# Key norms of a delta rule taken from 16 rows instead of 128, and the keys' rate factor moved to ScalarE

## The chip, the cores and the metric

The kernel runs on one core of one Trainium2 chip. The metric is the device time of one execution in microseconds (us); three executions of the kernel before took 2286.2, 2286.87 and 2287.71 us, so its time is the median, 2286.87 us.

## The reference, cut to what matters

Two transformer blocks are computed for 256 tokens of width 2048. The change lies in the first block, in the preparation of its time mixer (a delta rule with 16 heads of 64 channels). Of the reference these lines matter:

```python
a = jax.nn.sigmoid(a0 + za @ a_up)                                   # rate
kk = hs(k * k_k)                                                     # (tokens, 16 heads, 64)
kk = kk / jnp.maximum(jnp.linalg.norm(kk, axis=-1, keepdims=True), 1e-12)
k = k * (1.0 + (a - 1.0) * k_a)                                      # the keys' rate factor
y = wkv7_scan(r_h, decay, k_h, v_h, -kk, kk * a_h)
```

Each head of each token has one norm: 16 x 256 values in all. The rate factor `1 + (a - 1) k_a` can also be written `k_a a + (1 - k_a)`.

## The kernel before, in words

Channels lie on the partitions and tokens along the free axis. The 1024 channels of the mixer are eight tiles (`HM` = 8) of 128 partitions, so one tile holds two heads, and an array such as `kk`, `zk`, `ga`, `tmp1` or `tmp2` is 128 x 2048 elements.

The input projection runs as six groups, `split_kr(1)` to `split_kr(6)` (line 832), each of four units j = 0 to 3. A unit is a 128 x 2048 piece of the weights, loaded into the second half of `ring`. ScalarE copies its high part away (`high1`, line 1606, recorded as L1527), VectorE leaves the low part in its place (`low1`, line 2199, recorded as L2205), and TensorE does 48 products with it (recorded as L673). The places for high parts are few: `high_free` (line 291) says up to which unit TensorE must have come (semaphore `w_used`) before ScalarE may write the next one. So TensorE's end of a unit releases a copy on ScalarE, that releases a subtraction on VectorE, and that releases a later unit on TensorE.

Between the groups TensorE does four sets of products for the delta rule, each by `heads` (line 853, recorded as L856): eight products with fp32 operands into the four PSUM banks 4 to 7. In order: after `split_kr(2)` the decay, after `split_kr(3)` the sums of squares of the keys over each head (a matrix of ones by head, `headones`, so that each of the 64 rows of a head gets its sum), after `split_kr(4)` the rate (`a0`), after `split_kr(5)` the sums of r k r_k by head. All engines run their instructions in the written order, and the delta rule's steps are written between the `high1` and `low1` calls:

- ScalarE: line 1652 the squares, line 1658 the square root of all four banks into `tmp1`, line 1661 and 1663 exponentials, line 1667 the sigmoids of the rate into `ga`, then `high1(5, 2, 3)`.
- VectorE: lines 2253 to 2262 the maximum, four reciprocals of 128 x 512 each with `low1` calls between them, the product `kk * tmp1`; lines 2267 to 2269 the first part of `AR`; lines 2275 to 2282 the rate factor (eight `tensor_scalar`, L2277), its product with `zk` (L2279) and r k r_k (L2281), which the fourth set of products waits for.
- GpSimd is idle in this stage; it later computes `bonus` (line 3011).

SyncE issues the weight loads and is not touched.

Of the kernel before, what the change touches and what calls it, by code (L numbers as in the profile page):

```python
# [14 lines left out]
ALU = mybir.AluOpType  # L15
ACT = mybir.ActivationFunctionType
# [3 lines left out]
T = 256  # L20
# [9 lines left out]
HM = RW // P  # L30
C = 64
# [62 lines left out]
COL = {}  # L94
for _t, _rows in enumerate(ROWS):
# [6 lines left out]

SIGNALS = """
    w_used const_loaded zeroed rows_loaded norm_turned waup_loaded gup_loaded y_ready x_loaded sum_step
    out_stored w_low x_low rms_placed side_turned z_copied x1_low in_low head_sums wa_ready kk_squared head_acts
    rkr_ready bk_ready bk_copied bk_turned ar_ready score_masked score_copied bk_taken score_ready dt_ready d_ready d_added
    dt_turned f_ready f_masked df_ready corner_ready corner_placed shifted v_turned v_placed at_placed s_placed0 s_placed1
    zc_ready zc_copied u_ready u_placed0 u_placed1 s_ready pool_ready y_copied gate_copied yn_ready yn_turned
# [13 lines left out]
def build(nc, inp, consts, out):  # L122
# [12 lines left out]
    def r32(ap, early=False):  # L135

        end = ap.offset + sum((n - 1) * step for step, n in list(ap.ap)[1:])
        known = places[ap.tensor.name]
        if ap.tensor.name == "arena":
            known = known[-EARLY:] if early else known[:-EARLY]  # L140
        for c, n, t in known:
            if c <= ap.offset and end < c + n:
                return bass.AP(tensor=t, offset=ap.offset - c, ap=[[n, P]] + [list(d) for d in ap.ap][1:])

    def high_of(ap, early=False):

        return r32(ap, early).bitcast(F32)
# [6 lines left out]
    pcol = sbuf("pcol", [P, 2 * P])  # L154
    small = sbuf("small", [P, 128])
# [4 lines left out]
    R32_AT = [(WIDE_AT, 8640), (0, XH_AT + KT * T + 16)]  # L160

    Z_AT = 16 * (T + 1)
    GA_AT, A_AT = 27 * (T + 1) + 3 * 2048, 27 * (T + 1) + 5 * 2048
    SWL_AT = 25088
    R32_AT += [(SWL_AT, NA - SWL_AT)]
    R32_AT += [(at // 8 * 8, n + 8) for at, n in ((Z_AT, 2048), (GA_AT, 2048))]
    EARLY = 2
    arena = sbuf("arena", [P, NA], *R32_AT)
    PS = ctx.enter_context(nc.psum_tensor("PS", [P, 8, 512], F32))

    S = {n: ctx.enter_context(nc.semaphore(n)) for n in SIGNALS.split()}

    def con(name):
        at, n = CONST_AT[name]
        return cst[:, at:at + n]

    def col(name, i=0):
        return pcol[:, COL[name] + i:COL[name] + i + 1]
# [19 lines left out]
    def along(ap, n):  # L198

        return ap.unsqueeze(len(ap.shape)).broadcast_to(list(ap.shape) + [n])  # L200

    def woven(ap):

        return ap.rearrange("p (h i) -> p i h", h=2)
# [15 lines left out]
    ident, tri, eye64 = con("ident"), con("tri"), con("eye64")  # L220
# [23 lines left out]
    HALF = [LO, HI]  # L244
# [48 lines left out]
        return 0 if u < 2 else 4 if u < 4 else u + 2 if 4 < u < 16 else 5 if u == 4 else u + 3  # L293

    omu = small[:, 8:32]
    VM = area(AR_AT + 4096, HM, T)

    INV = (2, 3, 0, 1)
# [165 lines left out]
    def used(n, i=None, per=2, unit=4):  # L464

        v = 4 * n + unit
        return v if i is None else i * (4 * per) + v
# [183 lines left out]
    def _(pe):  # L651
# [156 lines left out]
        def narrow_fold():  # L808

            pe.wait_ge(S["n1_dve"], 8)  # L810
            pe.matmul(PS[0:32, 6, 0:T], ROWFOLD, ROWSUM, start=True, stop=True).then_inc(S["side_turned"], 1)
# [20 lines left out]
        def split_kr(n):  # L832

            if n > N_KRV:
                pe.wait_ge(S["z_copied"], n)
            for j in range(4):
                if n == N_KRV and j < 2:
                    pe.wait_ge(S["x1_low"], j + 1)
                if n == N_KRV and j == 1:
                    rows_turned()  # L840
                    narrow_fold()
                u = 4 * (n - N_KRV) + j
                pe.wait_ge(S["in_low"], u + 1)
                h, k0 = j // 2, j % 2 * 8
                wh, wl = (a.rearrange("p (k n) -> p k n", k=8) for a in (high_at(u), unit_at(1, j)))
                for f in range(2):
                    for k in range(8):
                        c = slice(f * P, (f + 1) * P)
                        mm = three(pair[n % 2][:, f, h * T:(h + 1) * T], (wh[:, k, c], wl[:, k, c]),
                                   (woven(XH1[j % 2][:, k, :]), woven(XL1[j % 2][:, k, :])), k0 + k == 0, k0 + k == KT - 1, True)  # L850
                mm.then_inc(S["w_used"], 1)

        def heads(lhs, rhs):

            for m in range(HM):
                mm = pe.matmul(PS[:, 4 + m // 2, m % 2 * T:(m % 2 + 1) * T], lhs(m), rhs(m), start=True, stop=True)  # L856
            mm.then_inc(S["head_sums"], 1)
# [4 lines left out]
        pe.wait_ge(S["wa_ready"], 2)  # L862
        heads(lambda m: waup[LO, m * P:(m + 1) * P], lambda m: Z[LO, 24, 1:ZW])
        split_kr(3)
        pe.wait_ge(S["kk_squared"], 1)
        pe.wait_ge(S["head_acts"], 1)
        heads(lambda m: con("headones"), lambda m: tmp2[:, m, :])
        split_kr(4)
        pe.wait_ge(S["head_acts"], 2)
        heads(lambda m: waup[HI, m * P:(m + 1) * P], lambda m: Z[HI, 24, 1:ZW])  # L870
        split_kr(5)
        pe.wait_ge(S["rkr_ready"], 1)
# [2 lines left out]
        split_kr(6)  # L875

        pe.wait_ge(S["bk_ready"], 1)
        pe.wait_ge(S["head_acts"], 5)
        for g in range(2 * (NCH - 1)):
            c, m0 = g // 2, g % 2 * 4  # L880
            if g >= 4:
# [635 lines left out]
    def _(act):  # L1517
# [88 lines left out]
        def high1(n, *js):  # L1606

            for j in js:
                u = 4 * (n - N_KRV) + j
                act.wait_ge(S[f"w_loaded{j}"], 16 * n)  # L1610
                if high_free(u):
                    act.wait_ge(S["w_used"], high_free(u))
                copy(r32(high_at(u), True), unit_at(1, j)).then_inc(S["in_high"], 1)
# [8 lines left out]
        def head_sigmoids(dst, bias):  # L1622
            for m in range(HM):
                ins = act.activation(dst[:, m, :], PS[:, 4 + m // 2, m % 2 * T:(m % 2 + 1) * T], ACT.Sigmoid, bias=col(bias, m))
            ins.then_inc(S["head_acts"], 1)
# [24 lines left out]
        high1(3, 3)  # L1650
        for m in range(HM):
            ins = act.activation(tmp2[:, m, :], zk[:, m, :], ACT.Square, scale=col("k_k", m))
        ins.then_inc(S["kk_squared"], 1)
        high1(4, 0, 1)
        z_out(3)
        high1(4, 2)
        act.wait_ge(S["head_sums"], 2)
        act.activation(tmp1.rearrange("p m t -> p (m t)"), banks4, ACT.Sqrt).then_inc(S["head_acts"], 1)
        high1(4, 3)
        act.wait_ge(S["lc_ready"], 1)  # L1660
        link(act.activation(tmp2, lw, ACT.Exp, scale=KAPPA))
        high1(5, 0)
        act.activation(lw, lw, ACT.Exp, scale=-KAPPA).then_inc(S["head_acts"], 1)
        high1(5, 1)
        z_out(4)
        act.wait_ge(S["head_sums"], 3)
        head_sigmoids(ga, "a0")
        high1(5, 2, 3)
        high1(6, 0, 1)
        act.wait_ge(S["head_sums"], 4)  # L1670
        z_out(5)
        high1(6, 2)
        act.wait_ge(S["ar_ready"], 1)
# [413 lines left out]
    def _(v):  # L2087
        steps = [0]

        def link(ins):  # L2090

            steps[0] += 1
            ins.then_inc(S["dve_step"], 1)
            v.wait_ge(S["dve_step"], steps[0])
# [104 lines left out]
        def low1(n, *js):  # L2199

            for j in js:
                u = 4 * (n - N_KRV) + j
                v.wait_ge(S["in_high"], u + 1)
                w = unit_at(1, j)
                v.tensor_tensor(r32(w), w, high_of(high_at(u), True), ALU.subtract).then_inc(S["in_low"], 1)  # L2205
# [11 lines left out]
        v.wait_ge(S["zeroed"], 3)  # L2217
        v.wait_ge(S["z_copied"], 1)
        v.tensor_scalar(omu, pcol[:, mu:mu + 24], -1.0, 1.0, ALU.mult, ALU.add)
        by = woven(RB1).unsqueeze(1).broadcast_to([P, 2, P, 2])  # L2220
        v.tensor_tensor(Z[:, 24:26, 1:ZW].rearrange("p b (i h) -> p b i h", h=2),
                        half(0)[:, 0:2, :].rearrange("p b (h i) -> p b i h", h=2), by, ALU.mult)
# [22 lines left out]
        for m in range(HM):  # L2245
            ins = v.tensor_tensor_scan(lw[:, m, :], con("keep"), lw[:, m, :], 0.0, ALU.mult, ALU.add)
        ins.then_inc(S["lc_ready"], 1)
        low1(4, 0, 1, 2)

        def reciprocals(m0, n):  # L2250
            return v.reciprocal(tmp1[:, m0:m0 + n], tmp1[:, m0:m0 + n])

        v.wait_ge(S["head_acts"], 2)
        link(v.tensor_scalar(tmp1, tmp1, 1e-12, None, ALU.max))
        reciprocals(0, 2)
        low1(4, 3)
        reciprocals(2, 2)
        low1(5, 0)
        reciprocals(4, 2)
        low1(5, 1)  # L2260
        link(reciprocals(6, 2))
        link(v.tensor_tensor(kk, kk, tmp1, ALU.mult))

        v.wait_ge(S["head_acts"], 3)
        lwc, kkc = (a.rearrange("p m (c j) -> p (m c) j", c=NCH) for a in (lw, kk))
# [6 lines left out]
        link(shift(0, VM))  # L2272
        low1(5, 3)

        v.wait_ge(S["head_acts"], 4)
        for m in range(HM):
            ins = v.tensor_scalar(tmp1[:, m, :], ga[:, m, :], 1.0, col("k_a", m), ALU.subtract, ALU.mult)  # L2277
        link(ins)
        link(v.scalar_tensor_tensor(zk, tmp1, 1.0, zk, ALU.add, ALU.mult))  # L2279
        for m in range(HM):  # L2280
            ins = v.scalar_tensor_tensor(tmp1[:, m, :], zr[:, m, :], col("r_k", m), zk[:, m, :], ALU.mult, ALU.mult)  # L2281
        ins.then_inc(S["rkr_ready"], 1)
# [706 lines left out]
    def _(pool):  # L2989
        steps = [0]  # L2990

        def link(ins):
            steps[0] += 1
            ins.then_inc(S["pool_step"], 1)
            pool.wait_ge(S["pool_step"], steps[0])
# [6 lines left out]
        pool.memset(Z[:, 0:16, 0:1], 0.0).then_inc(S["zeroed"], 1)  # L3002
        load_rows(pool, 1, "side_loaded")

        pool.wait_ge(S["w_used"], used(N_KRV + 3))
        for b in PB:
            pool.memset(b[:, 0:16], 0.0)
        link(pool.memset(ZP[:, :, 0:16], 0.0))
        pool.wait_ge(S["shifted"], 3)
        pool.wait_ge(S["head_acts"], 5)  # L3010
        for m in range(HM):
            ins = pool.tensor_tensor(bonus[:, m, :], kk[:, m, :], zv[:, m, :], ALU.mult)
        link(ins)
# [90 lines left out]
```

## Time and profile before

| what | us |
|---|---|
| median of the three runs shown | 2286.87 |
| span of the profiled execution, from its first to its last instruction | 2284.1 |
| time of the median outside that span | 2.8 |
| TensorE busy in the span | 2262.9 |
| VectorE busy | 1453.5 |
| ScalarE busy | 981.0 |
| GpSimd busy | 169.3 |

The granted clock of TensorE is 0.999 of full speed over the span, which is its level of 2.4 GHz. The stage that the change touches lies between 26 and 176 us of the span. A row of a timeline gives the start in us, the length in us, the engine, the line, the operation with its output and input, how many instructions were merged (x8), and in brackets how long the engine was idle before and what released it. Lengths of neighbouring instructions overlap a little, as the engines pipeline them. PEld is TensorE's weight load.

### The profile page before, as it was taken

Reading aid. Unit: us, or ns where it says so; the run is one execution under the profiler, and the core shown is the slowest. Engines: PE = TensorE matmul, PEld = TensorE weight load, DVE = VectorE, ACT = ScalarE, POOL = GpSimd, SP = SyncE. Lnnn points to the kernel's source line nnn. Section 1 sums busy time; section 2 is a strip of 40 time slices with the busy share of each in tenths; the row PEclk is TensorE's granted clock in tenths of the full one; section 3 lists DMA queues with packets and bytes.
Section 4 is the critical chain, followed back from the end, with each engine's and each line's share of the span. In section 5 each row is a group of like instructions: output and inputs, shape, how many; then the busy total and the mean of one; then the engine's idle time right before and its main releaser. Section 6 shows DMA issues by size and latency. Waiting matters only on the chain.

```text
span 2284.1 us, 34500 instructions
## 1 busy us (share of the span) xinstructions
PE 2262.9 (99%) x15676; PEld 2054.8 (90%) x15676; DVE 1453.5 (64%) x1214; ACT 981.0 (43%) x931; POOL 169.3 (7%) x136
## 2 busy tenths in 40 slices
PE   9999999999999999999999999999999999999999
PEld 8998988998988988988889999888998998999898
DVE  6699676664665665665558559686655665565564
ACT  5653355433333333344544364475343433433442
POOL 1004110110110110110000000100000000011000
PEclk9999999999999999999999999999999999999999
DMA  8553166656665656666556655345555655665644
GB/s 252 174 163 90 34 238 199 207 192 211 194 215 190 212 193 205 200 231 209 175 179 190 190 183 151 117 142 184 193 194 199 224 187 184 221 211 176 227 160 147
DMA packets 335306, 425.06 MB, mean 186 GB/s; under 512 B 4521, under 2 KB 249625, under 8 KB 334777
## 3 DMA queue, kind: packets, MB, share of 16 engines
q1 hardware_dynamic: 333465, 418.50, 56.2%
q0 software_dynamic: 1552, 4.23, 0.6%
q8 instruction: 123, 2.02, 0.4%
q14 instruction: 22, 0.18, 0.0%
q10 hardware_dynamic: 144, 0.13, 0.0%
HBM read 420.75 MB, written 2.10 MB: 185 GB/s over the span
## 4 chain that ended last, share of the span: by engine, by line
PE 94%; DVE 5%; ACT 1%; issue 0%; DMA 0%; DVEq 0%; SPq 0%; ACTq 0%
PE PS L673 51%; PE PS L719 23%; PE PS L721 11%; PE PS L937 1%; DVE ring_r L2205 1%; PE PS L718 1%; PE PS L738 1%; PE PS L1129 1%; PE PS L856 0%; PE PS L1200 0%; ACT arena_r L1527 0%; PE PS L1010 0%; PE PS L1065 0%; PE PS L1057 0%; PE PS L1319 0%
## 5 line engine op out<-in xcount | busy, mean ns | idle before, releaser
L1527 ACT ACTIVATE arena_r<-ring 128x2048 fp32r<-128x2048 f32 (+1 forms) x394 | 689.9, 1759 | 934.2 <-PE PS L673 536.1
L2147 DVE TENSOR_TENSOR ring_r<-ring,arena_r 128x2048 fp32r<-128x2048 f32 x316 | 721.5, 2290 | 489.9 <-ACT arena_r L1527 489.9
L719 PE MATMUL PS<-arena_r,arena_r 128*128 128x512 f32 x2432 | 789.7, 382 | 0.0
L673 PE MATMUL PS<-arena_r,arena_r 128*128 128x512 f32 (+2 forms) x2128 | 707.6, 346 | 0.9 <-DVE actT_r L2138 0.7
L721 PE MATMUL PS<-arena_r,ring_r 128*128 128x256 f32 x2280 | 621.5, 273 | 0.0
L673 PE MATMUL PS<-ring_r,arena_r 128*128 128x512 f32 (+1 forms) x1504 | 523.3, 361 | 1.2 <-DVE ring_r L2205 1.2
L719 PEld LDWEIGHTS PS<-arena_r,arena_r 128*128 128x128 f32 x2432 | 449.1, 189 | 56.2
L673 PE MATMUL PS<-arena_r,actT_r 128*128 128x512 f32 (+1 forms) x1184 | 442.1, 373 | 0.0
L721 PEld LDWEIGHTS PS<-arena_r,ring_r 128*128 128x128 f32 x2280 | 437.4, 192 | 4.0
L673 PEld LDWEIGHTS PS<-arena_r,arena_r 128*128 128x128 f32 (+1 forms) x2128 | 401.5, 189 | 42.9 <-issue 4.8
L673 PEld LDWEIGHTS PS<-ring_r,arena_r 128*128 128x128 f32 x1504 | 277.4, 190 | 35.7 <-issue 3.1
L673 PEld LDWEIGHTS PS<-arena_r,actT_r 128*128 128x128 f32 x1184 | 224.0, 189 | 30.0
L673 PE MATMUL PS<-actT_r,arena_r 128*128 128x256 f32 (+1 forms) x656 | 180.4, 275 | 0.0
L673 PE MATMUL PS<-arena_r,ring_r 128*128 128x256 f32 x640 | 176.0, 275 | 0.0
L673 PE MATMUL PS<-ring_r,actT_r 128*128 128x256 f32 x832 | 143.3, 278 | 1.6 <-DVE ring_r L2205 1.6
L673 PE MATMUL PS<-ring_r,ring_r 128*128 128x256 f32 x512 | 140.8, 275 | 0.0
L673 PEld LDWEIGHTS PS<-ring_r,actT_r 128*128 128x128 f32 x832 | 126.4, 192 | 4.2 <-DVE ring_r L2205 2.1
L673 PEld LDWEIGHTS PS<-actT_r,arena_r 128*128 128x128 f32 (+1 forms) x656 | 124.9, 190 | 0.3 <-issue 0.2
L673 PEld LDWEIGHTS PS<-arena_r,ring_r 128*128 128x128 f32 x640 | 122.9, 192 | 0.0
L3036 POOL TENSOR_TENSOR arena_r<-arena,cst 128x1024 fp32r<-128x1024 f32 x16 | 62.0, 3876 | 612.9 <-DVE arena L2509 612.9
L2540 DVE TENSOR_TENSOR ring_r<-ring,arena_r 128x1024 fp32r<-128x1024 f32 x56 | 68.4, 1235 | 50.4 <-ACT arena_r L1527 50.3
L673 PEld LDWEIGHTS PS<-ring_r,ring_r 128*128 128x128 f32 x512 | 98.3, 192 | 0.0
(381 smaller groups left out, 1639.1 us busy)
## 6 DMA issues: line engine op xcount, KB each, us to landing
ring<-in_w_ffn_up SPq DMA_DIRECT2D x32, 2048.0 KB, 9.4
ring<-in_w_ffn_down SPq DMA_DIRECT2D x32, 2048.0 KB, 7.9
ring<-in_w_in SPq DMA_DIRECT2D x22, 2048.0 KB, 8.2
ring<-in_w_gate SPq DMA_DIRECT2D x22, 2048.0 KB, 8.2
ring<-in_w_up SPq DMA_DIRECT2D x22, 2048.0 KB, 8.2
ring<-in_w_in SPq DMA_DIRECT2D x32, 1024.0 KB, 5.4
ring<-in_w_out SPq DMA_DIRECT2D x16, 2048.0 KB, 8.8
ring<-in_w_down SPq DMA_DIRECT2D x12, 2048.0 KB, 8.1
```

Of the source, the lines that this page charges most:

```text
L673: mm = pe.matmul(dst, r32(w, early)[rows], r32(x, early)[rows], start=first and q == 0, stop=last and q == 2)
L718: pe.matmul(dst[:, 0:T], r32(wl[:, k, c]), r32(high), start=False, stop=False)
L719: mm = pe.matmul(dst, r32(wh[:, k, c]), r32(beside(high, low)), start=x == 0, stop=x == KT - 1)
L721: mm = pe.matmul(dst[:, 0:T], r32(wl[:, k, c]), r32(high), start=False, stop=False)
L738: mm = pe.transpose(PS[:, 8 - banks + j % banks, q * T + t * P:q * T + (t + 1) * P], xs[:, t, k * P:(k + 1) * P], ident)
L937: mm = pe.matmul(PS[h, bank, at:at + C], lhs(h, m, c, e), rhs(h, m, c, e), start=True, stop=True)
L1129: mm = pe.matmul(PS[:, 4 + t, :], pT[:, k, t * P:(t + 1) * P], pproj[:, c, k, :], start=(k == 0), stop=(k == 1))
L1527: return act.activation(dst, src, ACT.Copy, scale=scale)
L2147: v.tensor_tensor(r32(u), u, high_of(high_home(n, i, j)), ALU.subtract).then_inc(S["w_low"], counts(units, j))
L2205: v.tensor_tensor(r32(w), w, high_of(high_at(u), True), ALU.subtract).then_inc(S["in_low"], 1)
L2540: v.tensor_tensor(r32(u), u, high_of(HIH[q % 4]), ALU.subtract).then_inc(S["w_low"], 1)
L3036: pool.tensor_tensor(r32(XD[:, 4 * c:4 * c + 4]), RQ[c % 2], one, ALU.mult).then_inc(S["ffn1_high"], 1)
```

## The change

- TensorE: `norm_sums` takes the place of the second `heads` set. The eight products accumulate in one bank, with the one-hot matrix `pick` as weights, so that row h and row 32 + h (h = 0 to 15) hold the sum of squares of head h: 48 rows x 256 tokens. It also waits until GpSimd has made `pick` and `spread`.
- ScalarE takes the square root of 48 x 256 instead of 128 x 2048, before `high1(4, 2)` instead of after it.
- VectorE takes maximum and reciprocal on 48 x 256, rounds the result to fp32r, and leaves in the rows 32 to 47 what the rounding lost.
- TensorE: `norm_spread`, inside `split_kr(4)` ahead of its last unit, multiplies by the one-hot `spread` (eight fp32r products with 48 rows of weights, 256 columns each) and so brings each norm's inverse to the 64 rows of its head, in banks 4 to 7.
- VectorE multiplies `kk` by these banks, straight from PSUM, after `low1(5, 0)`. The third set, `heads` for the rate, now waits for that product (`kk_norms` 4), as it writes the same banks.
- ScalarE makes the rate factor: eight Identity activations with scale `k_a` and bias `oka` = 1 - k_a, behind the sigmoids and ahead of `high1(5, 2)`. VectorE's eight `tensor_scalar` go, and its product with `zk` becomes a plain one.
- GpSimd makes `pick` (five memsets) and `spread` (two products with 1024 elements in a row, on 32 and on 16 partitions) once TensorE is done with the narrow projection.

```diff
@@ build
+    oka = small[:, 100:108]
+    NORM, NSPLIT = tmp1[0:48, 0, :], area(NORM_AT, T)
+    spread, pick = r32(area(AR_AT, 16, C), True), area(AR_AT + 1040, 62)
@@ TensorE
+                if n == N_KRV + 3 and j == 3:
+                    norm_spread()
+        def norm_sums():
+            for m in range(HM):
+                mm = pe.matmul(PS[0:48, 4, 0:T], pick[:, 14 - 2 * m:62 - 2 * m], tmp2[:, m, :],
+                               start=m == 0, stop=m == HM - 1)
+            mm.then_inc(S["head_sums"], 1)
+        def norm_spread():
+            pe.wait_ge(S["kk_norms"], 3)
+            for m in range(HM):
+                mm = pe.matmul(PS[:, 4 + m // 2, m % 2 * T:(m % 2 + 1) * T],
+                               spread[0:48, 2 * m:2 * m + 2, :].rearrange("p a b -> p (a b)"), r32(NSPLIT, True)[0:48], start=True, stop=True)
+            mm.then_inc(S["head_sums"], 1)
-        pe.wait_ge(S["kk_squared"], 1)
+        pe.wait_ge(S["kk_norms"], 2)
         pe.wait_ge(S["head_acts"], 1)
-        heads(lambda m: con("headones"), lambda m: tmp2[:, m, :])
+        norm_sums()
         split_kr(4)
-        pe.wait_ge(S["head_acts"], 2)
+        pe.wait_ge(S["kk_norms"], 4)
         heads(lambda m: waup[HI, m * P:(m + 1) * P], lambda m: Z[HI, 24, 1:ZW])
@@ ScalarE
-        high1(4, 2)
         act.wait_ge(S["head_sums"], 2)
-        act.activation(tmp1.rearrange("p m t -> p (m t)"), banks4, ACT.Sqrt).then_inc(S["head_acts"], 1)
-        high1(4, 3)
+        act.activation(NORM, PS[0:48, 4, 0:T], ACT.Sqrt).then_inc(S["head_acts"], 1)
+        high1(4, 2, 3)
...
-        act.wait_ge(S["head_sums"], 3)
+        act.wait_ge(S["head_sums"], 4)
         head_sigmoids(ga, "a0")
+        act.wait_ge(S["head_acts"], 4)
+        for m in range(HM):
+            ins = act.activation(tmp1[:, m, :], ga[:, m, :], ACT.Identity, scale=col("k_a", m), bias=oka[:, m:m + 1])
+        ins.then_inc(S["head_acts"], 1)
         high1(5, 2, 3)
@@ VectorE
+        v.tensor_scalar(oka, pcol[:, COL["k_a"]:COL["k_a"] + HM], -1.0, 1.0, ALU.mult, ALU.add)
...
-        low1(4, 0, 1, 2)
-        def reciprocals(m0, n):
-            return v.reciprocal(tmp1[:, m0:m0 + n], tmp1[:, m0:m0 + n])
+        low1(4, 0, 1)
         v.wait_ge(S["head_acts"], 2)
-        link(v.tensor_scalar(tmp1, tmp1, 1e-12, None, ALU.max))
-        reciprocals(0, 2)
-        low1(4, 3)
-        reciprocals(2, 2)
+        link(v.tensor_scalar(NORM, NORM, 1e-12, None, ALU.max))
+        link(v.reciprocal(NORM, NORM))
+        link(v.tensor_copy(r32(NSPLIT, True)[0:48], NORM))
+        v.tensor_tensor(r32(NSPLIT, True)[32:48], NORM[32:48], high_of(NSPLIT, True)[32:48], ALU.subtract)\
+            .then_inc(S["kk_norms"], 1)
+        low1(4, 2, 3)
         low1(5, 0)
-        reciprocals(4, 2)
+        v.wait_ge(S["head_sums"], 3)
+        v.tensor_tensor(kk.rearrange("p m t -> p (m t)"), kk.rearrange("p m t -> p (m t)"),
+                        PS[:, 4:8, :].rearrange("p b n -> p (b n)"), ALU.mult).then_inc(S["kk_norms"], 1)
         low1(5, 1)
-        link(reciprocals(6, 2))
-        link(v.tensor_tensor(kk, kk, tmp1, ALU.mult))
+        v.wait_ge(S["kk_norms"], 4)
...
-        v.wait_ge(S["head_acts"], 4)
-        for m in range(HM):
-            ins = v.tensor_scalar(tmp1[:, m, :], ga[:, m, :], 1.0, col("k_a", m), ALU.subtract, ALU.mult)
-        link(ins)
-        link(v.scalar_tensor_tensor(zk, tmp1, 1.0, zk, ALU.add, ALU.mult))
+        v.wait_ge(S["head_acts"], 5)
+        link(v.tensor_tensor(zk, tmp1, zk, ALU.mult))
@@ GpSimd
+        pool.wait_ge(S["w_used"], used(N_WAG))
+        link(pool.memset(pick, 0.0))
+        for e in range(2):
+            for at in (14, 46):
+                ins = pool.memset(pick[HALF[e], at + e:at + e + 1], 1.0)
+        link(ins)
+        for rows in (slice(0, 32), slice(32, 48)):
+            one_hot = along(ident[rows, rows.start:rows.start + 16], C)
+            ins = pool.tensor_tensor(spread[rows], one_hot, one_hot, ALU.mult)
+        ins.then_inc(S["kk_norms"], 1)
         pool.wait_ge(S["w_used"], used(N_KRV + 3))
```

The counts that later steps wait for move with it (`head_sums` and `head_acts` by one), and four more views of the arena are declared for fp32r.

## Rows read from the trace of the kernel before

**Rows 1.** The page, part 1: busy time of each engine, whole span.

```profile
PE 2262.9 (99%) x15676; PEld 2054.8 (90%) x15676; DVE 1453.5 (64%) x1214; ACT 981.0 (43%) x931; POOL 169.3 (7%) x136
```

**Rows 2.** The chain that ended last, in order of time: start, length, what.

```profile
34.23 37.72 PE PS L673 x336
...
116.90 1.92 ACT actT_r L1527
...
145.81 3.27 DVE arena L2281 x8
149.13 3.73 PE PS L856 x16
```

**Rows 3.** Waits of weight loads, 125 to 150 and 150 to 176 us: total, times, longest.

```profile
PEld PS L856 <- DVE arena L2281: 1.5, 1, 1.5
...
PEld PS L673 <- DVE ring_r L2205: 0.7, 1, 0.7
```

**Rows 4.** Timeline of TensorE, the sets of products and one unit of group 5.

```profile
97.07 3.63 PE L856 MATMUL PS<-arena,cst 128*128 128x256 f32 x16
...
122.07 3.29 PE L856 MATMUL PS<-arena,xs 64*128 64x256 f32 x14
...
136.88 0.49 PE L673 MATMUL PS<-ring_r,actT_r 128*128 128x256 f32 x2 [0.18 <-DVE ring_r L2205]
...
149.13 3.73 PE L856 MATMUL PS<-arena,cst 128*128 128x256 f32 x16 [1.26 <-DVE arena L2281]
```

**Rows 5.** Timeline of VectorE between 100 and 180 us.

```profile
106.58 3.35 DVE L2251 RECIPROCAL arena<-arena 128x512 f32<-128x512 f32 x1
...
118.84 2.29 DVE L2205 TENSOR_TENSOR ring_r<-ring,actT_r 128x2048 fp32r<-128x2048 f32 x1 [3.50 <-ACT actT_r L1527]
...
129.83 2.29 DVE L2262 TENSOR_TENSOR arena<-arena 128x2048 f32<-128x2048 f32 x1
...
134.54 2.28 DVE L2205 TENSOR_TENSOR ring_r<-ring,actT_r 128x2048 fp32r<-128x2048 f32 x1
...
141.26 2.19 DVE L2277 TENSOR_SCALAR arena<-arena,pcol 128x256 f32<-128x256 f32 x8
...
178.86 0.69 DVE L2323 TENSOR_TENSOR arena<-PS,cst 128x512 f32<-128x512 f32 x1 [0.90 <-PE PS L898]
```

**Rows 6.** Timeline of ScalarE between 80 and 135 us.

```profile
80.30 3.32 ACT L1527 ACTIVATE arena<-arena,pcol 128x256 f32<-128x256 f32 x8
...
102.11 1.28 ACT L1658 ACT_TABLE_LOAD   x1
...
122.23 1.91 ACT L1527 ACTIVATE actT_r<-ring 128x2048 fp32r<-128x2048 f32 x1 [1.62 <-PE PS L673]
...
128.37 3.03 ACT L1624 ACTIVATE arena<-PS,pcol 128x256 f32<-128x256 f32 x8
131.44 1.92 ACT L1527 ACTIVATE actT_r<-ring 128x2048 fp32r<-128x2048 f32 x1
```

**Rows 7.** GpSimd beside VectorE: its products (min/median/max ns), then single rows of both.

```profile
L3012 POOL TENSOR_TENSOR arena<-arena x8: 635/817/2689, 183.2 to 190.3; 128x256 f32<-128x256 f32 x8
...
185.58 2.72 DVE L2205 TENSOR_TENSOR ring_r<-ring,actT_r 128x2048 fp32r<-128x2048 f32 x1
...
432.34 3.87 POOL L3036 TENSOR_TENSOR arena_r<-arena,cst 128x1024 fp32r<-128x1024 f32 x1 [107.24 <-DVE arena L2509]
...
432.18 2.28 DVE L2147 TENSOR_TENSOR ring_r<-ring,arena_r 128x2048 fp32r<-128x2048 f32 x1
...
122.20 0.16 POOL L3007 MEMSET xs<- 128x16 f32 x2 [113.84 <-PE PS L673]
```

**Rows 8.** The start of the projection: TensorE's narrow part, then two subtractions of VectorE.

```profile
24.69 1.93 PE L805 MATMUL PS<-actT,arena 128*32 128x256 f32 x32
...
35.72 2.29 DVE L2205 TENSOR_TENSOR ring_r<-ring,actT_r 128x2048 fp32r<-128x2048 f32 x1 [2.43 <-ACT actT_r L1527]
...
45.77 2.29 DVE L2205 TENSOR_TENSOR ring_r<-ring,arena_r 128x2048 fp32r<-128x2048 f32 x1 [4.39 <-ACT arena_r L1527]
```

More of the change, by code:

```diff
@@ L104 @@
     w_used const_loaded zeroed rows_loaded norm_turned waup_loaded gup_loaded y_ready x_loaded sum_step
-    out_stored w_low x_low rms_placed side_turned z_copied x1_low in_low head_sums wa_ready kk_squared head_acts
+    out_stored w_low x_low rms_placed side_turned z_copied x1_low in_low head_sums wa_ready kk_norms head_acts
     rkr_ready bk_ready bk_copied bk_turned ar_ready score_masked score_copied bk_taken score_ready dt_ready d_ready d_added
@@ L165, in build @@
     R32_AT += [(SWL_AT, NA - SWL_AT)]
-    R32_AT += [(at // 8 * 8, n + 8) for at, n in ((Z_AT, 2048), (GA_AT, 2048))]
-    EARLY = 2
+    NORM_AT = 27 * (T + 1) + T
+    R32_AT += [(at // 8 * 8, n + 8) for at, n in ((Z_AT, 2048), (GA_AT, 2048), (NORM_AT, T),
+                                                         (27 * (T + 1) + 5 * 2048, 1024))]
+    EARLY = 4
     arena = sbuf("arena", [P, NA], *R32_AT)
@@ L877, in _ @@
         pe.wait_ge(S["bk_ready"], 1)
-        pe.wait_ge(S["head_acts"], 5)
+        pe.wait_ge(S["head_acts"], 6)
         for g in range(2 * (NCH - 1)):
@@ L1652, in _ @@
             ins = act.activation(tmp2[:, m, :], zk[:, m, :], ACT.Square, scale=col("k_k", m))
-        ins.then_inc(S["kk_squared"], 1)
+        ins.then_inc(S["kk_norms"], 1)
         high1(4, 0, 1)
         z_out(3)
-        high1(4, 2)
         act.wait_ge(S["head_sums"], 2)
-        act.activation(tmp1.rearrange("p m t -> p (m t)"), banks4, ACT.Sqrt).then_inc(S["head_acts"], 1)
-        high1(4, 3)
+        act.activation(NORM, PS[0:48, 4, 0:T], ACT.Sqrt).then_inc(S["head_acts"], 1)
+        high1(4, 2, 3)
         act.wait_ge(S["lc_ready"], 1)
@@ L1665, in _ @@
         z_out(4)
-        act.wait_ge(S["head_sums"], 3)
+        act.wait_ge(S["head_sums"], 4)
         head_sigmoids(ga, "a0")
+        act.wait_ge(S["head_acts"], 4)
+        for m in range(HM):
+            ins = act.activation(tmp1[:, m, :], ga[:, m, :], ACT.Identity, scale=col("k_a", m), bias=oka[:, m:m + 1])
+        ins.then_inc(S["head_acts"], 1)
         high1(5, 2, 3)
         high1(6, 0, 1)
-        act.wait_ge(S["head_sums"], 4)
+        act.wait_ge(S["head_sums"], 5)
         z_out(5)
@@ L3003, in _ @@
         load_rows(pool, 1, "side_loaded")
+        pool.wait_ge(S["w_used"], used(N_WAG))
[7 more added lines that the diff above has]
+            ins = pool.tensor_tensor(spread[rows], one_hot, one_hot, ALU.mult)
+        ins.then_inc(S["kk_norms"], 1)
         pool.wait_ge(S["w_used"], used(N_KRV + 3))
@@ L3009, in _ @@
         pool.wait_ge(S["shifted"], 3)
-        pool.wait_ge(S["head_acts"], 5)
+        pool.wait_ge(S["head_acts"], 6)
         for m in range(HM):
```

## The prediction, made before the changed kernel ran

> **What bounds the kernel now.** I read the page first: TensorE is busy for 2262.9 of the 2284.1 us of the span [rows 1], so a change in the other engines can only give back what TensorE idles in its stage, and whatever is added to TensorE is paid in full. Then the chain of work that ended last: from 34 to 117 us it is nothing but TensorE's products [rows 2], so the square root, the reciprocals and the rest of the delta rule's preparation lie beside them. From 116.9 to 149.1 us the chain leaves TensorE and runs through a copy of ScalarE and then through VectorE without a break, down to the eight steps of L2281, which release the fourth set of products (L856 at 149.13) [rows 2]. VectorE is late there. What that costs is in the waits: the weight loads of that set waited 1.5 us, and 0.7 us are lost once more in group 6 [rows 3]. Group 5 has one more wait, 0.18 us at its third unit [rows 4]. That is all that a lighter VectorE could give back: under 2 us.
>
> Two figures serve throughout. A unit of the projection is 48 products, and 336 took 37.72 us [rows 2]: 0.1123 us each, 5.39 us a unit. A set of eight fp32 products is 16 records and 3.63 to 3.73 us [rows 4].
>
> **The change part by part.** *GpSimd's one-hot matrices.* They start when the narrow part ends, 24.69 + 1.93 = 26.6 us [rows 8], on an engine that idles until 122 us [rows 7], and are wanted at 97 us [rows 4]. So their own length is free. Their price would be what they do to VectorE. The trace has both sides of that: VectorE's subtraction, 2.29 us elsewhere [rows 5], took 2.72 us while GpSimd ran products, and one of GpSimd's products, 635 ns at the least, took 2689 ns [rows 7]: its own time and nearly the whole subtraction. So each waits for an instruction of the other. The 1024-element product of L3036 started 0.16 us behind a subtraction of 2.28 us and took 3.87 us [rows 7]; if it waited until that one ended (434.4), 1.8 us were its own. With two products of about 1.8 to 2 us, alternating with the subtractions of group 1, the second unit's is late by 1.6 us and the third's by 2.5, and the fourth (35.72, after an idle time of 2.43 [rows 8]) starts as before. TensorE wants the third unit at 34.23 + 5.39 = 39.6 us, and it would be there at 35.8. I take nothing; the other end is a rival below. The Trainium skill has a rule for it, in "SBUF — State Buffer", section "Who interferes with whom": a VectorE instruction with two SBUF inputs and a GpSimd instruction that reads SBUF shut each other out for whole instructions. The trace agrees, with the 2689 ns above.
>
> *norm_sums.* Eight fp32 products of 256 columns as before, in 16 records. Output rows fall from 128 to 48, but the set with 64 rows of input took the same as the one with 128, so I take no change; from -0.3 to +0.1 us (the spread of the sets, 3.63 to 3.73, and weight loads that may be shorter).
>
> *Square root, maximum, reciprocal, split.* The root of 48 x 256 starts behind norm_sums, at 97.07 + 3.63 = 100.7 us; with a table load of 1.28 us [rows 6] and some 0.5 us of its own it ends by 102.5. On VectorE a 256-element step is 0.27 us (2.19 / 8) and the reciprocal half of 3.35 [rows 5]: some 2.8 us for the four steps, so the split is ready at 105.3. The spread wants it at 100.7 + 3 x 5.39 = 116.9. The third unit's copy, now behind the root, ends at 104.5, its subtraction at 107.6, and TensorE wants it at 111.5. No cost. VectorE loses four reciprocals (13.4 us) and most of the maximum; this goes into time in which it waits.
>
> *norm_spread.* Eight fp32r products of 256 columns, in TensorE's order ahead of the last unit of group 4: 8 x 0.1123 = 0.90 us, in full on the path. Bounds 0.8 and 1.86 us (if they ran at the pace of fp32, 3.73 / 16 each).
>
> *The product with kk.* This is the first new wait. VectorE cannot take it before low1(5, 0), which starts at 118.84 because ScalarE's copy starts at 116.90, and that is released by TensorE's third unit, ahead of the spread, so unchanged [rows 2, 5]. It ends at 121.1; the product, 128 x 2048, runs 2.29 us as from SBUF (0.69 us for 512 columns from PSUM shows no surcharge [rows 5]; bounds 2.2 and 2.5) and ends at 123.4. Before, the rate's set started at 122.07 [rows 4]; TensorE is now ready for it at 122.07 + 0.90 = 122.97 and waits 0.43 us. Queued behind that wait is all of group 5.
>
> *The rate factor on ScalarE.* This is the second new wait, and the larger one. ScalarE's copy at 122.23 waited for TensorE's end of group 4 [rows 6]; it moves with the spread to 123.1. Behind it, in order, stand the copies out of PSUM, a table load, the sigmoids (128.37, now 129.3; the rate's set is done by 123.4 + 3.73 = 127.1, so it does not hold them) and, at 131.44, the copy of unit (5, 2) [rows 6], which now starts at 132.3 less the eight Identity steps. Eight such steps from SBUF with a per-partition scale took 3.32 us as a group [rows 6], some 3.2 from start to start; a bias may add to that; PSUM sources gave 3.03 with a bias. I take 3.2, bounds 2.9 and 4.0. So the copy runs from 135.5 to 137.5, and the subtraction low1(5, 2), which was at 134.54 [rows 5], ends at 139.8. TensorE had begun this unit at 136.88 [rows 4]; it is now ready for it at 123.4 + 3.73 + 2 x 5.39 = 137.9 and starts at 139.9: 2.0 us of waiting. VectorE, with the 2.19 us of L2277 gone [rows 5], stands idle meanwhile. The Trainium skill speaks against this step, in "ScalarE: Activation LUTs", section "Rules for kernel authors": adds and multiplies belong on VectorE. The trace agrees for this shape, 3.32 against 2.19 us, though here it is the place in ScalarE's queue that costs.
>
> *What the old wait becomes.* After low1(5, 2) at 139.8 VectorE has a shift, low1(5, 3), the product with zk and the eight steps of L2281: 2.2 + 2.2 + 2.3 + 3.3 = 10.0, ready at 149.9. TensorE is done with group 5 at 139.9 + 2 x 5.39 = 150.7. The old wait of 1.5 us [rows 3] is gone, and the fourth set starts at 150.7 instead of 149.13 [rows 4]. In group 6 copies and subtractions are released by TensorE's own units, so the 0.7 us there [rows 3] stay, and everything behind moves by the same amount.
>
> Sum: +0.90 (spread) +0.43 (wait for kk) +2.0 (wait for the third unit) -0.3 (the old wait there, 136.88 against 122.07 + 3.73 + 10.78) -1.5 (the old wait for L2281) = +1.5 us. The span would be 2285.6 us; with the 2.8 us outside it, 2288.4 us, which is 1.5 above the median. With the bounds (spread 0.8 to 1.86, kk 2.2 to 2.5, Identity 2.9 to 4.0, norm_sums -0.3 to +0.1) it is +0.8 to +3.3: 2287.7 to 2290.2 us.
>
> **The rivals.** *A: VectorE's time wins.* The waits for VectorE go and no new one comes: -0.3 -1.5 +0.9 = -0.9, so 2286.0 us. For it: VectorE did hold the fourth set, and loses over 15 us of work. Against it: the copy of unit (5, 2) followed the sigmoids without a gap, so the Identity group would have to take under 1.2 us instead of 3.2.
>
> *B: GpSimd holds VectorE in group 1 (the slower side).* If a one-hot product needs p us of its own and shuts the subtractions out, the fourth subtraction of group 1 ends at 27.6 + 2p + 6.7 instead of 38.0. Behind it VectorE has the shift of the narrow part, which ScalarE's next copies wait for, then low1(2, 0), done at 48.1 before and wanted at 34.23 + 3 x 5.39 = 50.4: 2.3 us of cover. With all 3.87 us of L3036 as p [rows 7], the delay is 4.0 and the loss 1.7 us: 2290.1 us. From p = 4.6 us on, the loss of 3.1 joins the 1.5 above and the kernel is over 0.2% slower (2291.5). For it: the mutual waiting in the rows. Against it: no row gives a 1024-element product over 3.9 us, and the split above gives it 1.8.
>
> *C: Identity changes ScalarE's tables.* A load of 1.28 us [rows 6] in front of the eight steps moves the third unit by as much: 2289.7 us. For it: three functions in this stage have one. Against it: the copies between them, with scales, have none. The Trainium skill ("ScalarE: Activation LUTs", section "Table sets: the hidden batching unit") says that identity is in every set; no run here shows Identity yet.
>
> *D: the change doesn't do what it says.* VectorE's time does fall, but its steps are not what TensorE waits for; that is my forecast already, in another form.
>
> **How the numbers follow.** 0.2% of the time, 4.6 us, is about what a measurement of this kernel can tell from no change. Forecast 0.66 (2287.7 to 2290.2), A 0.13, B 0.10 (0.04 of it over 0.2%), C 0.07, anything else 0.04, half of it on either side over 0.2%. The likeliest gives 2288.4 us. The range goes from A, 2286.0, to 2290.6, which takes in B and C in their lesser form. Faster 0.02, within 0.2% 0.92, slower 0.06.
>
> **What would show it.** Right: eight products of 0.9 us at 116.9 us; the rate's set at 123.4, released by VectorE's product; ScalarE's copy of unit (5, 2) near 135.5, straight behind the Identity group, and a wait of TensorE of about 2 us at that unit; no wait at the fourth set, near 150.7. Wrong: the third unit of group 5 waiting for nothing (A), a table load ahead of Identity (C), the first unit of group 2 waiting for VectorE and subtractions of 4 us beside GpSimd's products (B). If the fourth set starts within 0.5 us of 149.1, my reading of ScalarE's queue is wrong.

## The result, and the profile after

The changed kernel takes 2291.01 us (median of 21 runs, 2289.3 to 2293.92); the kernel before, beside it, 2286.33 us (21 runs, 2285.68 to 2289.48). The ratio is 1.0019, with a 95% interval from 1.0013 to 1.0024: slower by 4.7 us, 0.4 us above the end of the range that was given. The profiled execution took 2290.62 us, with a span of 2288.8 us against 2284.1 before.

The page's busy times, as in [rows 1]:

```profile
PE 2266.2 (99%) x15684; PEld 2056.5 (90%) x15684; DVE 1442.6 (63%) x1206; ACT 983.6 (43%) x939; POOL 175.9 (8%) x143
```

VectorE did lose 11 us of work (1453.5 before), and TensorE gained 3.3 us of busy time with only eight more products. That is the first sign: eight products of the spread are about 1 us, so the rest points at products that ran slower.

The timeline of TensorE after, the lines that answer to [rows 4] and the spread between them:

```profile
97.08 3.67 PE L863 MATMUL PS<-arena 128*48 128x256 f32 x16
...
116.95 1.21 PE L871 MATMUL PS<-arena_r,arena_r 48*128 48x256 f32 x8
...
123.65 3.72 PE L878 MATMUL PS<-arena,xs 64*128 64x256 f32 x16
...
141.26 0.49 PE L678 MATMUL PS<-ring_r,actT_r 128*128 128x256 f32 x2 [2.98 <-DVE ring_r L2230]
...
153.71 3.63 PE L878 MATMUL PS<-arena,cst 128*128 128x256 f32 x16
```

Set against [rows 4]: the rate's set starts 1.58 us later (123.65 against 122.07), the third unit of group 5 4.38 us later (141.26 against 136.88, after a wait of 2.98 us), the fourth set 4.58 us later (153.71 against 149.13). Of the 4.7 us of the whole span 4.58 are there at 153.71: the loss lies in this stage and hardly anything is added behind it.

ScalarE's timeline ahead of that wait, as in [rows 6]:

```profile
123.82 1.91 ACT L1549 ACTIVATE actT_r<-ring 128x2048 fp32r<-128x2048 f32 x1 [2.96 <-PE PS L678]
...
129.97 3.03 ACT L1646 ACTIVATE arena<-PS,pcol 128x256 f32<-128x256 f32 x8
133.04 4.05 ACT L1691 ACTIVATE arena<-arena,small,pcol 128x256 f32<-128x256 f32 x8
136.99 3.69 ACT L1549 ACTIVATE actT_r<-ring 128x2048 fp32r<-128x2048 f32 x2
```

The Identity group (L1691) stands between the sigmoids and the copy of unit (5, 2), and ScalarE does not idle between them. VectorE's answer, as in [rows 5]:

```profile
121.30 2.28 DVE L2285 TENSOR_TENSOR arena<-arena,PS 128x2048 f32<-128x2048 f32 x1
...
138.92 2.29 DVE L2230 TENSOR_TENSOR ring_r<-ring,actT_r 128x2048 fp32r<-128x2048 f32 x1 [8.48 <-ACT actT_r L1549]
```

VectorE, the engine that was made lighter, idles for 8.48 us in front of the subtraction that TensorE waits for.

The last piece is the granted clock of TensorE after that wait, from the busy times by stretch (stretch, length, busy time and instructions, clock as a share of 2.4 GHz, share of the DMA engines, GB/s):

```profile
141.00:142.00 1.00, 0.74 (x6) 1.00 1.07 382
142.00:143.00 1.00, 1.00 (x8) 0.63 0.90 302
143.00:144.00 1.00, 1.00 (x7) 0.50 0.00 0
144.00:145.00 1.00, 1.00 (x6) 0.50 0.00 0
145.00:146.00 1.00, 1.00 (x8) 0.66 0.00 0
146.00:147.00 1.00, 1.00 (x11) 1.00 0.07 16
```

Behind the idle time the clock falls to its lower level, 1.2 GHz, from about 142.3 to 145.7 us, and a stretch of 1 us holds 6 to 8 products instead of 11. The 96 products from 141.26 to the fourth set take 12.45 us; at 5.39 us a unit they would take 10.78. These 1.7 us are in no step of the prediction.

### The profile page after: what moved, and what is told of

The parts are those of the page before. It is cut to its first block, busy times and chain, and to the rows that moved or that the text cites. A ratio compares the mean times of both kernels' runs of the same rounds, so it can differ in the third digit from the quotient of the medians.

```text
span 2288.8 us, 34523 instructions
## 1 busy us (share of the span) xinstructions
PE 2266.2 (99%) x15684; PEld 2056.5 (90%) x15684; DVE 1442.6 (63%) x1206; ACT 983.6 (43%) x939; POOL 175.9 (8%) x143
## 4 chain that ended last, share of the span: by engine, by line
PE 95%; DVE 3%; ACT 1%; issue 0%; DVEq 0%; POOL 0%; ACTq 0%; POOLq 0%
PE PS L678 51%; PE PS L724 23%; PE PS L726 11%; PE PS L959 1%; PE PS L723 1%; DVE ring_r L2230 1%; PE PS L743 1%; PE PS L1151 1%; PE PS L1222 0%; ACT arena_r L1549 0%; PE PS L1032 0%; PE PS L1087 0%; PE PS L1079 0%; PE PS L878 0%; PE PS L1341 0%
```

## The experiments

The theory after the result: the Identity group, by its place in ScalarE's queue, makes TensorE wait for 3 us, and that wait also brings the clock down, which costs 1.7 us more. The rivals, by the numbers that the expectations use: 1, the norms' part costs most; 2, the loss comes later than this stage; 3, the wait alone costs and the clock does not matter. The times of all runs, each beside runs of the kernel before on the same chip (ratio with its 95% interval):

| kernel | us | before beside it | ratio |
|---|---|---|---|
| norms alone | 2287.84 | 2286.16 | 1.0008 (0.9999 to 1.0017) |
| rate factor alone, ahead of the copy | 2290.04 | 2285.76 | 1.0018 (1.0009 to 1.0027) |
| all, rate factor behind the copy | 2285.47 | 2286.16 | 0.9997 (0.9988 to 1.0006) |
| all, the wait filled | 2288.50 | 2286.16 | 1.0015 (1.0006 to 1.0024) |
| all, rate factor halved | 2286.78 | 2286.16 | 1.0003 (0.9994 to 1.0011) |
| rate factor alone, behind the copy | 2285.01 | 2285.76 | 0.9997 (0.9988 to 1.0006) |
| behind the copy, spread twice | 2287.03 | 2286.46 | 1.0003 (0.9994 to 1.0012) |
| behind the copy, one-hot products three times | 2290.93 | 2286.46 | 1.0015 (1.0006 to 1.0024) |

### One part at a time

The norms alone, the rate factor back on VectorE:

```diff
...
         head_sigmoids(ga, "a0")
-        act.wait_ge(S["head_acts"], 4)
-        for m in range(HM):
-            ins = act.activation(tmp1[:, m, :], ga[:, m, :], ACT.Identity, scale=col("k_a", m), bias=oka[:, m:m + 1])
-        ins.then_inc(S["head_acts"], 1)
         high1(5, 2, 3)
...
```

VectorE's eight steps for the factor and the product with `zk` are as in the kernel before again.

> The norms in 16 rows stay, the rate factor goes back to VectorE. Theory (the loss is ScalarE's Identity group ahead of the copy of unit (5, 2), first as a wait of 3 us and then as the lower clock behind that wait): the copy starts right behind the sigmoids at 133.0 us, TensorE does not wait at that unit, the clock stays at 2.4 GHz, the fourth set starts near 150.2 us (VectorE again late by 1.3 us there), so 2287.4 us, 1.0 over before. Rival 1 (the norms' part costs most: the spread, the wait for the product with kk, GpSimd's one-hot products): the time stays above 2290 us. Rival 2 (the loss comes later than 176 us): the fourth set is early, yet the time stays near 2291 us.

Measured: 2287.84 us. ScalarE's timeline, then TensorE's:

```profile
132.93 1.91 ACT L1548 ACTIVATE actT_r<-ring 128x2048 fp32r<-128x2048 f32 x1
...
150.39 3.73 PE L877 MATMUL PS<-arena,cst 128*128 128x256 f32 x16 [1.48 <-DVE arena L2301]
```

The copy of unit (5, 2) starts at 132.93 (expected 133.0), the wait at that unit is gone, and the fourth set starts at 150.39 (expected 150.2), again after a wait for VectorE. The norms' part thus costs 1.3 us at that point, out of the 4.58. Rival 1 falls. The time is 1.7 us over before (expected 1.0), with an interval that holds 1.

The rate factor alone, on the kernel before:

```diff
...
+        act.wait_ge(S["kk_squared"], 2)
+        act.wait_ge(S["head_acts"], 4)
+        for m in range(HM):
+            ins = act.activation(tmp1[:, m, :], ga[:, m, :], ACT.Identity, scale=col("k_a", m), bias=oka[:, m:m + 1])
+        ins.then_inc(S["head_acts"], 1)
         high1(5, 2, 3)
...
```

VectorE's eight `tensor_scalar` go, as in the change, and its product with `kk` now raises the signal that ScalarE waits for here.

> The kernel before with the rate factor alone moved to ScalarE, ahead of the copy of unit (5, 2); the norms stay in 128 rows. As it writes where the product with kk reads, it also waits for that product (132.1 us). Theory (wait and clock): Identity from 132.2 to 136.1 us, the copy to 138.1, the subtraction to 140.4, TensorE ready at 136.6 waits 3.8 us, the clock falls behind it, the fourth set starts near 152.9 us instead of 149.1, so about 2290.0 us. Rival 1 (the norms' part costs most): at most 2287 us. Rival 3 (no part for the clock): 2288.3 us.

Measured: 2290.04 us, 4.3 over before. TensorE's timeline and its clock by stretch:

```profile
140.60 0.80 PE L674 MATMUL PS<-ring_r,actT_r 128*128 128x256 f32 x2 [3.69 <-DVE ring_r L2211]
...
154.17 3.63 PE L857 MATMUL PS<-arena,cst 128*128 128x256 f32 x16
```

```profile
138.00:140.00 2.00, 0.00 (x0) 0.89 0.97 284
140.00:142.00 2.00, 1.40 (x6) 0.50 0.68 238
142.00:144.00 2.00, 2.00 (x12) 0.50 0.00 0
144.00:146.00 2.00, 2.00 (x11) 0.50 0.00 0
146.00:148.00 2.00, 2.00 (x18) 0.90 0.03 8
```

The wait is 3.69 us (expected 3.8). The clock is at 1.2 GHz from about 139.6 us, 1.0 us before the wait ends, to 146.4 us, twice as long as in the changed kernel. So the 96 products take 13.57 us, 2.8 more than 10.78, and the fourth set is at 154.17 (expected 152.9). This one move, without any of the norms' part, is nearly as dear as the whole change.

### The same work in another place

```diff
...
         head_sigmoids(ga, "a0")
+        high1(5, 2)
         act.wait_ge(S["head_acts"], 4)
         for m in range(HM):
             ins = act.activation(tmp1[:, m, :], ga[:, m, :], ACT.Identity, scale=col("k_a", m), bias=oka[:, m:m + 1])
         ins.then_inc(S["head_acts"], 1)
-        high1(5, 2, 3)
+        high1(5, 3)
...
```

> All of the change stays; the eight Identity steps only move behind the copy of unit (5, 2). Theory (the place in ScalarE's queue costs, by the wait and by the lower clock behind it): no wait at unit (5, 2), full clock, no wait at the fourth set, which starts near 148.9 us, so 2286.1 us, the same as before within 0.3 us. Rival 1 (the norms' part costs most): still above 2290 us. Rival 3 (the wait alone costs, 3.1 us, the clock's fall would come anyway): about 2287.9 us.

Measured: 2285.47 us. ScalarE's Identity group and TensorE's fourth set:

```profile
135.01 4.04 ACT L1692 ACTIVATE arena<-arena,small,pcol 128x256 f32<-128x256 f32 x8
...
149.01 3.63 PE L878 MATMUL PS<-arena,cst 128*128 128x256 f32 x16
```

```profile
140.00:142.00 2.00, 2.00 (x21) 1.00 1.00 332
142.00:144.00 2.00, 2.00 (x21) 1.00 0.48 166
```

The group is as long as before (4.04 us), the fourth set starts at 149.01 without a wait (expected 148.9, before 149.13), and the clock is full in this stage. The place in the queue is what cost, not the work. All of the change with this order takes what the kernel before takes.

The rate factor alone in that place, on the kernel before, whose norms stay in 128 rows:

```diff
...
-        high1(5, 2, 3)
+        high1(5, 2)
+        act.wait_ge(S["kk_squared"], 2)
+        act.wait_ge(S["head_acts"], 4)
+        for m in range(HM):
+            ins = act.activation(tmp1[:, m, :], ga[:, m, :], ACT.Identity, scale=col("k_a", m), bias=oka[:, m:m + 1])
+        ins.then_inc(S["head_acts"], 1)
+        high1(5, 3)
...
```

> The kernel before with the rate factor alone moved to ScalarE, but behind the copy of unit (5, 2). Theory: ScalarE has idle time there, VectorE loses 2.2 us ahead of the steps that release the fourth set, so the old wait of 1.5 us shrinks to nothing and the fourth set starts near 147.6 us: 2284.9 us, 1.4 under before. Rival (the copy of unit (5, 3), now behind the Identity steps, becomes late): that copy from 137.3 us, its subtraction to 141.5, wanted at 142.3; if it is late by over 1 us, no gain.

Measured: 2285.01 us against 2285.76 beside it. TensorE's timeline:

```profile
147.77 3.63 PE L857 MATMUL PS<-arena,cst 128*128 128x256 f32 x16
```

The old wait [rows 3] is gone and the fourth set starts 1.36 us earlier than before, as expected (147.6). It is the earliest of all kernels here; its ratio of 0.9997 still holds 1, so that it beats the kernel before is shown at this row and not in the time. Together with the 1.26 us that the norms alone cost there (150.39 against 149.13) it accounts for the 0.12 us by which all of the change in this order is early: the norms in 16 rows take back most of what the rate factor gives.

### The wait and the clock apart

TensorE is kept busy while it waits, with six fp32 products that nobody reads:

```diff
...
             for j in range(4):
+                if n == N_KRV + 4 and j == 2:
+                    pe.wait_ge(S["head_acts"], 4)
+                    for _ in range(6):
+                        pe.matmul(PS[:, 4, 0:T], con("headones"), con("levels")[:, 0:T], start=True, stop=True)
...
```

They write a bank that the sigmoids read, so they wait for the sigmoids (`head_acts` 4).

> The changed kernel with six fp32 products of no use (about 2.8 us) on TensorE ahead of the third unit of group 5, in the time in which it waits there; nothing else is touched. Theory (clock): the unit starts at 141.2 us as in the changed kernel, but at 2.4 GHz throughout, so its 96 products up to the fourth set take 10.8 us instead of 12.45 and the time falls by 1.7 us, to 2289.3 us. Rival (the wait costs by its length alone and the lower clock does not matter or comes anyway): 2291.0 us, or more.

Measured: 2288.50 us, 2.5 under the changed kernel and 2.3 over before. TensorE's timeline and one row of its clock:

```profile
123.90 3.72 PE L882 MATMUL PS<-arena,xs 64*128 64x256 f32 x16
...
138.37 2.75 PE L852 MATMUL PS<-cst 128*128 128x256 f32 x12
...
141.50 0.49 PE L678 MATMUL PS<-ring_r,actT_r 128*128 128x256 f32 x2 [0.38 <-DVE ring_r L2234]
...
152.32 3.63 PE L882 MATMUL PS<-arena,cst 128*128 128x256 f32 x16
```

```profile
142.00:144.00 2.00, 2.00 (x20) 1.00 0.50 173
```

The unit starts no earlier (141.50; this execution is 0.25 us later from the rate's set on, 123.90 against 123.65), the clock stays at 2.4 GHz, and the 96 products take 10.82 us instead of 12.45. Work added to the bound engine made this stage shorter. The lower clock is a cost of its own, 1.6 us in these rows. In the times it is less clear: the fastest runs are 1.6 us apart as well (2287.66 against 2289.3) and six of the eleven runs are under every run of the changed kernel, but the other five lie between 2290.76 and 2292.79, and the intervals of the two ratios overlap. What makes those five longer, and the rest of the 2.5 us between the medians, stays open.

Half of the cause: four Identity steps ahead of the copy, four behind it.

```diff
...
-        for m in range(HM):
+        for m in range(4):
             ins = act.activation(tmp1[:, m, :], ga[:, m, :], ACT.Identity, scale=col("k_a", m), bias=oka[:, m:m + 1])
+        high1(5, 2)
+        for m in range(4, HM):
+            ins = act.activation(tmp1[:, m, :], ga[:, m, :], ACT.Identity, scale=col("k_a", m), bias=oka[:, m:m + 1])
         ins.then_inc(S["head_acts"], 1)
-        high1(5, 2, 3)
+        high1(5, 3)
...
```

> The changed kernel with four of the eight Identity steps ahead of the copy of unit (5, 2) and four behind it: half of the cause. Theory (wait and clock): the copy starts 2.0 us earlier, TensorE waits 1.1 us instead of 3.1, which the clock outlasts (before, waits of 1.5 us stayed at 2.4 GHz), the fourth set starts near 150.0 us, so 2287.2 us: a fall of 3.8 us for 2.0 us less of waiting. Rival (each us of waiting costs one us): a fall of 2.0 us, to 2289.0 us.

Measured: 2286.78 us. TensorE's timeline and its clock after the wait:

```profile
139.36 0.49 PE L678 MATMUL PS<-ring_r,actT_r 128*128 128x256 f32 x2 [1.00 <-DVE ring_r L2233]
...
150.18 3.63 PE L878 MATMUL PS<-arena,cst 128*128 128x256 f32 x16
```

```profile
140.00:142.00 2.00, 2.00 (x20) 1.00 1.04 352
```

The wait falls from 2.98 to 1.00 us and the fourth set comes 3.53 us earlier (150.18 against 153.71): 2.0 us less of waiting gave back 3.5, since the clock stayed at 2.4 GHz behind 1.0 us. Together with the filled wait this settles the clock's part.

### Two prices

The spread issued twice, on the kernel with the Identity steps behind the copy:

```diff
...
-            for m in range(HM):
+            for m in [*range(HM), *range(HM)]:
...
```

> The kernel with the Identity steps behind the copy of unit (5, 2), and the spread's eight products issued twice, the second time over the first. The rate's set stands at 123.65 us there and in the changed kernel, 1.6 later than before, of which 0.9 was forecast for the spread. Theory (each product of the spread costs its own pace of 0.12 us on TensorE, the rest is the change-over between kinds of products and the wait for the product with kk): the rate's set moves by 8 x 0.12 = 0.9 us, as the kk product at 123.6 is then early, less the present wait there of 0.2: 0.7 us, to about 2286.2 us. Rival (the products themselves are slower than those of the projection, 1.15 to 1.3 us for eight): 1.0 to 1.2 us more, 2286.6 us.

TensorE's timeline:

```profile
116.94 2.17 PE L871 MATMUL PS<-arena_r,arena_r 48*128 48x256 f32 x16
124.59 3.72 PE L878 MATMUL PS<-arena,xs 64*128 64x256 f32 x16
```

Sixteen products take 2.17 us where eight take 1.21 (after): eight cost 0.96 us, 0.12 each, which is the theory's pace. But the rate's set comes 0.94 us later (124.59 against 123.65) and not 0.7: there was no wait for the product with `kk` that they could have used up. The time, 2287.03 us against 2286.46, is above both forecasts (2286.2 and 2286.6) and settles nothing: its interval and that of the kernel that it is built on overlap. The profiled execution, 2289.77 us, has a clock of 0.66 between 190 and 200 us, where that kernel has a full one: its lag behind that kernel is 0.76 us at 181.10 us and 4.1 us at 495 us, so it carries some 3 us that come later than the spread.

GpSimd's one-hot products issued three times each:

```diff
...
             one_hot = along(ident[rows, rows.start:rows.start + 16], C)
+            for _ in range(2):
+                link(pool.tensor_tensor(spread[rows], one_hot, one_hot, ALU.mult))
             ins = pool.tensor_tensor(spread[rows], one_hot, one_hot, ALU.mult)
...
```

> The kernel with the Identity steps behind the copy of unit (5, 2), and each of GpSimd's two one-hot products issued three times in a row. Theory (a GpSimd product of 1.8 us and a VectorE instruction with two SBUF inputs shut each other out, one for one): six products alternate with the three subtractions of group 1 and then with the shift of the narrow part, which ends near 46.8 instead of 41.3 us; of these 5.5 us the 2.3 us of cover ahead of group 2 are free, the rest, 3.2 us, shows as a wait of TensorE at its first unit: 2288.7 us, or 2290.4 if the clock falls behind that wait as in the changed kernel. Rival (GpSimd's products only slow the subtractions that they meet, and the rest of the time is free): 2285.5 us, no wait at group 2.

Measured: 2290.93 us against 2286.46. VectorE's timeline, TensorE's first unit of group 2, and the clock behind it:

```profile
39.25 1.86 DVE L2245 TENSOR_SCALAR small<-pcol 128x24 f32<-128x24 f32 x1
...
43.51 2.10 DVE L2254 TENSOR_TENSOR arena<-arena 32x256 f32<-32x256 f32 x1
...
53.74 0.77 PE L678 MATMUL PS<-ring_r,arena_r 128*128 128x256 f32 x2 [3.33 <-DVE ring_r L2231]
```

```profile
52.00:54.00 2.00, 0.26 (x1) 0.85 0.95 326
54.00:56.00 2.00, 2.00 (x10) 0.50 0.56 183
```

TensorE waits 3.33 us (expected 3.2), and the clock falls there too, from about 53.4 to 56.8 us. VectorE's shift of the narrow part is 5.6 us later than in the changed kernel (its last steps, L2257, start at 45.65 us, there at 40.05); less the 3.33 us of waiting that leaves 2.3 us. So the cover of 2.3 us that the prediction worked out for GpSimd's products is right, and two products stay well inside it.

## Why the prediction was wrong, point by point

*What bounds the kernel.* Right: VectorE's late chain cost under 2 us, and lightening it could give back no more; the kernel with the rate factor alone behind the copy got 1.36 us of it.

*GpSimd.* Right. The rows after, GpSimd's two products and the subtractions between them:

```profile
27.23 2.16 POOL L3036 TENSOR_TENSOR arena_r<-cst 32x1024 fp32r<-32x1024 f32 x1
...
29.45 3.85 POOL L3036 TENSOR_TENSOR arena_r<-cst 16x1024 fp32r<-16x1024 f32 x1
...
27.90 3.64 DVE L2230 TENSOR_TENSOR ring_r<-ring,arena_r 128x2048 fp32r<-128x2048 f32 x1
...
31.47 3.98 DVE L2230 TENSOR_TENSOR ring_r<-ring,actT_r 128x2048 fp32r<-128x2048 f32 x1
```

The second unit's subtraction ends at 31.5 and the third's at 35.5 us (forecast 35.8); TensorE waits for neither. The Trainium skill ("SBUF — State Buffer", section "Who interferes with whom") has each shut the other out for a whole instruction, and the alternation here agrees: 3.98 us are 2.29 of its own and 1.7 behind GpSimd.

*norm_sums.* Mis-sized: the products take much the same (3.67 us), but the last product of the third unit of group 4 starts at 116.75 instead of 116.50, 0.25 us later than before. The delay arises where group 4 begins: its first weight load starts at 100.68 instead of 100.32, though the set before it started at the same time. Why is not shown.

*norm_spread.* Mis-sized: 0.90 us forecast; from that last product to the next unit it costs 1.24 (118.10 less 116.61 before, less the 0.25), and the first product of that unit takes 0.09 us longer to the next (118.10 to 118.42, before 116.61 to 116.84): 1.33 in all. 0.96 are the products, and the rest lies at the changes from one kind of product to the other, before and behind the spread, which the sum left out.

*The product with kk.* 0.43 us forecast, nothing measured. The product was ready at 123.58 (forecast 123.4), but TensorE came later than forecast. The last product ahead of the rate's set, after and before:

```profile
123.45 0.28 PE L678 MATMUL PS<-ring_r,ring_r 128*128 128x256 f32 x1
...
121.86 0.28 PE L673 MATMUL PS<-ring_r,ring_r 128*128 128x256 f32 x1
```

From its start to that of the set it is 0.20 us after (123.65) and 0.21 before (122.07), so TensorE did not wait. That the two terms come to 1.33 us as forecast, all of it now in the spread, is luck; with the 0.25 of norm_sums the rate's set is 1.58 us later.

*The rate factor on ScalarE.* Right in place and mechanism, small in size. The copy of unit (5, 2) starts at 136.99 instead of 135.5: 0.7 us by TensorE's later end of group 4 (123.82 instead of 123.1), and 0.75 by the Identity steps, 3.95 us from start to start instead of 3.2; the bound of 4.0 held. The value was taken from Copy steps with one per-partition operand (3.32 us as a group); these are Identity steps with two, and no run tells which of the two makes the difference. The wait became 2.98 instead of 2.0 us.

*What the old wait becomes.* This is the step that failed. It let the two units after the wait run at the pace of all others, "139.9 + 2 x 5.39". They took 12.45 us instead of 10.78, since the clock fell behind the wait. The prediction has no term for the clock; without these 1.7 us the time would be about 2289.3 us, an estimate from the median, and inside the range in spite of the mis-sized terms. The 0.7 us of waiting in group 6 stayed, as forecast.

*The sum.* Forecast +1.5 us, measured +4.58 at the fourth set: the difference of 3.05 us is +0.25 at the rate's set, +1.1 from there to the end of the wait and +1.7 by the clock. The base was high by 0.5: the median of three runs, 2286.87, against 2286.33 of 21. The profiled execution after has 1.8 us outside its span; with as much, the one before took about 2285.9 us, and the 2.8 us of the prediction compared one execution's span with another's time.

*The rivals.* A fell as it was put. With the other order no new wait comes, as in A, but the fourth set is then 0.12 us earlier than before and not 0.9, as the spread and norm_sums took 1.58 us and not 0.90. B did not happen, and its price is confirmed by the tripled products. C did not happen: no table load stands between the sigmoids and L1691. The Trainium skill ("ScalarE: Activation LUTs", section "Table sets: the hidden batching unit") has identity in every set, and these rows agree.

## What to carry to other kernels

Before work is moved to an idle engine, look for what stands behind it in that engine's queue: four us of ScalarE's work cost nothing behind one copy and 4.3 us ahead of it. And when a forecast holds a wait of the bound engine, its clock belongs to the sum: here 3 us of waiting cost 1.7 us more, and with useless products in the wait the work behind it took 1.6 us less.

## What the runs showed of the hardware that was not expected

TensorE's clock: in group 5 it stayed at 2.4 GHz behind a wait of 1.00 us (halved), and at the fourth set behind one of 1.48 us (norms alone). With waits of 2.98 us (changed kernel) and 3.33 us (one-hot products three times) it fell to 1.2 GHz for 3.4 us, and with one of 3.69 us (rate factor alone) for 6.8 us. The fall came 1.0 us after the wait of 2.98 us had ended, but 1.0 us before the end of the longest. What lies between 1.5 and 2.9 us was not tried.

The length of one wait does not decide it alone. Near 190 us every kernel here has two waits of 1.1 to 1.2 us with a set of 16 short products between them. The second wait and the clock behind it, with the norms alone, and then the second wait with the rate factor behind the copy:

```profile
192.89 2.08 PE L919 MATMUL PS<-arena 64*128 64x128 f32 x16 [1.17 <-DVE arena L2350]
...
194.00:196.00 2.00, 2.00 (x15) 0.50 0.09 22
...
191.42 1.16 PE L920 MATMUL PS<-arena 64*128 64x128 f32 x16 [1.19 <-DVE arena L2354]
```

The clock fell there in the profiled executions of the norms alone, the halved group and the two kernels of the prices, and in no other, so in these rows the same set took 2.08 and 1.16 us. What decides it is open. The Trainium skill ("TensorE: Matmul & The Clock Gate", section "What's actually happening") says that a monitor of TensorE's activity sets this clock; the filled wait agrees, as the same time without idling kept it at 2.4 GHz.

An instruction with one input in SBUF can wait for GpSimd too: VectorE's `tensor_scalar` on 128 x 24 (L2245) took 1.86 us beside the tripled one-hot products and ended at 41.11 us, with the GpSimd product that ran until 41.07; it took 0.17 us in the changed kernel, where GpSimd was done by then.

The times of one kernel spread by 2 to 5 us (the changed kernel's from 2289.3 to 2293.92). The clock near 190 us may be part of that: the execution with the spread twice that lost some 3 us there was also one of the two slowest of its eleven. As one execution of each kernel was profiled, this is not shown.
